# Paged attention: weights turned and values issued one group later, maximum behind four key pairs, two value buffers, ninth key slice on all column groups

**Profile.** One profiled execution on the slowest core, in us unless ns is written; L12 is line 12 of the kernel. 1 busy time (PEld: TensorE's weight loads), 2 busy tenths in 40 slices (PEclk: granted clock), 3 DMA queues, 4 the chain that ended last, 5 costly groups with the idle time before them and its releaser, 6 DMA issues.

```text
span 1928.2 us, 34850 instructions
## 1 busy us (share of the span) xinstructions
PE 1828.8 (95%) x15046; PEld 1588.4 (82%) x15046; DVE 1226.9 (64%) x1575; ACT 569.7 (30%) x962; POOL 571.0 (30%) x392
## 2 busy tenths in 40 slices
PE   7999999898899999999998899999999999999999
PEld 6988889885565334448997699999999999999998
DVE  5597885565677977875432756882576276375475
ACT  5232321343544454552121531210021011011026
POOL 2221222240000334423224533332333333333530
PEclk9999999998999999999999999999999999999999
DMA  7121221141000988843124511111111211211202
GB/s 242 45 56 35 56 57 45 39 136 33 1 1 1 365 319 313 333 173 132 33 81 143 182 55 44 56 28 50 55 40 41 60 42 34 61 44 37 84 23 91
DMA packets 162310, 176.75 MB, mean 92 GB/s; under 512 B 21983, under 2 KB 146933, under 8 KB 157773
## 3 DMA queue, kind: packets, MB, share of 16 engines
q1 hardware_dynamic: 146240, 93.54, 16.5%
q0 software_dynamic: 7168, 75.50, 10.3%
q10 hardware_dynamic: 8750, 5.49, 1.0%
HBM read 161.33 MB, written 13.27 MB: 91 GB/s over the span
## 4 chain that ended last, share of the span: by engine, by line
PE 74%; DVE 18%; ACT 4%; issue 3%; DMA 1%; POOL 1%; SPq 0%; ACTq 0%; DVEq 0%; POOLq 0%
PE PS L777 17%; PE PS L779 17%; PE PS L778 17%; PE PS L1068 4%; PE PS L814 4%; PE PS L1101 3%; DVE Sst L1942 2%; PE PS L1009 2%; DVE ct L2371 2%; PE PS L987 2%; PE PS L1083 1%; PE PS L1058 1%; DVE small L2134 1%; DVE ct L2391 1%; PE PS L965 1%
## 5 line engine op out<-in xcount | busy, mean ns | idle before, releaser
L715 POOL CAST whi<-wraw 128x1024 fp32r<-128x1024 f32 (+4 forms) x142 | 138.8, 978 | 924.7 <-PE PS L779 868.7
L777 PE MATMUL PS<-BH,whi 128*128 128x344 f32 x1152 | 368.9, 320 | 0.0
L778 PE MATMUL PS<-BL,whi 128*128 128x344 f32 x1152 | 367.1, 319 | 0.0
L779 PE MATMUL PS<-BH,wlo 128*128 128x344 f32 x1152 | 367.0, 319 | 0.0
L717 POOL TENSOR_TENSOR wlo<-wraw,whi 128x1024 fp32r<-128x1024 f32 (+4 forms) x142 | 312.8, 2203 | 11.4
L778 PEld LDWEIGHTS PS<-BL,whi 128*128 128x128 f32 x1152 | 216.2, 188 | 0.5 <-issue 0.5
L777 PEld LDWEIGHTS PS<-BH,whi 128*128 128x128 f32 x1152 | 216.2, 188 | 0.5 <-issue 0.5
L779 PEld LDWEIGHTS PS<-BH,wlo 128*128 128x128 f32 x1152 | 216.2, 188 | 0.0
L777 PE MATMUL PS<-XH,whi 128*128 128x344 f32 x528 | 179.0, 339 | 3.4 <-DVE XL L1830 3.4
L2282 DVE TENSOR_TENSOR XT<-PS,XT 128x1032 f32<-128x1032 f32 x48 | 59.2, 1233 | 181.2 <-PE PS L779 181.1
L778 PE MATMUL PS<-XL,whi 128*128 128x344 f32 x528 | 170.8, 323 | 0.0
(11 more groups left out here) (438 smaller groups left out, 3678.3 us busy)
## 6 DMA issues: line engine op xcount, KB each, us to landing
wraw<-in_w_up_dram SPq DMA_DIRECT2D x44, 512.0 KB, 3.9
wraw<-in_w_in_dram SPq DMA_DIRECT2D x20, 512.0 KB, 4.1
wraw<-in_w_down_dram SPq DMA_DIRECT2D x24, 256.0 KB, 2.9
wraw<-in_w_down_dram SPq DMA_DIRECT2D x16, 320.0 KB, 3.2
xt_kept<-XT SPq DMA_DIRECT2D x1, 4128.0 KB, 12.6
XT<-xt_kept SPq DMA_DIRECT2D x1, 4128.0 KB, 13.8
xstage<-in_x_prompt_dram SPq DMA_DIRECT2D x8, 512.0 KB, 9.9
wraw<-in_w_out_dram SPq DMA_DIRECT2D x8, 512.0 KB, 4.8
```

The lines of the kernel that those rows point to most:

```text
L715: gp.tensor_copy(hi, raw).then_inc(w_hi_done, 1)
L777: pe.matmul(out, wh[:, t, 0:m], hi[:, tile(t), s], start=(t == first), stop=False)
L778: pe.matmul(out, wh[:, t, 0:m], low, start=False, stop=False)
L779: ins = pe.matmul(out, wl[:, t, 0:m], hi[:, tile(t), s], start=False, stop=(t == last))
```

**Starting point.**

| what | value |
|---|---|
| time, median of 3 runs | 1927.96 us (1922.22 to 1928.49) |
| the profiled execution's own time | 1930.02 us |
| its span in the trace | 1928.2 us |
| TensorE matmul busy | 1828.8 us (95%) |
| VectorE busy | 1226.9 us (64%) |
| ScalarE busy | 569.7 us (30%) |
| GpSimd busy | 571.0 us (30%) |
| mean DMA rate over the span | 92 GB/s |
| granted TensorE clock | 0.986 |

**Computes.**

```python
q_lat = jnp.einsum('bthn,lhn->bthl', q_nope, w_uk)
s_past = (jnp.einsum('bthl,bpl->bhtp', q_lat, ckv_past)
          + jnp.einsum('bthr,bpr->bhtp', q_rope, krope_past))
...
p = jax.nn.softmax(s, axis=-1).astype(c_kv.dtype)
lat = (jnp.einsum('bhtp,bpl->bthl', p[..., :P], ckv_past)
       + jnp.einsum('bhts,bsl->bthl', p[..., P:], c_kv))
```

**Modification.** On TensorE the turn of group g moves from the slices of group g+1 to those of group g+2, and its values from behind the slices of g+1 to behind the slices of g+2; the last two groups are finished after the loop. On VectorE the maximum of group g comes behind all four key pairs of group g+1 and no longer between the third and the fourth. On ScalarE the copies follow that order, the exponential comes last in a step, and its releases count on a semaphore of their own (`ps`). The value tiles `Og` get a second buffer, used by sequences in turn. The ninth latent-or-rotary slice (s = 8), which ran as four matmuls of 512 columns on one column group, becomes sixteen of 128 columns on all four column groups. The diff, without the declarations of the semaphore and a wait at the end:

```diff
@@ -159,10 +159,12 @@
         rc1, rk1, KRT1, KPT1, KPT2, qlatR, qlat, qr = place(
             XT0, W0, *page(1), ("KRT1", [P, 512], F32), *[(f"KPT{n}", [P, 1024], F32) for n in (1, 2)],
             ("qlatR", [P, 2 * KV * 2, NS, H], F32), ("qlat", [P, KV, NS, H], F32), ("qr", [P, NS, H], F32))
-        Oacc, sel32, rc2, rk2, rc3, rk3, KPT3, KPT4 = place(
-            A0, A1, ("Oacc", [P, NS, KVL + 4], F32), ("sel32", [P, 32], F32), *page(2), *page(3), *[(f"KPT{n}", [P, 1024], F32) for n in (3, 4)])
+        Oacc, sel32, rc2, rk2, rc3, rk3, KPT3, KPT4, Og0 = place(
+            A0, A1, ("Oacc", [P, NS, KVL + 4], F32), ("sel32", [P, 32], F32), *page(2), *page(3), *[(f"KPT{n}", [P, 1024], F32) for n in (3, 4)],
+            ("Og0", [P, NG, KVL], F32))
         pieces, rk4 = place(R1, Q0, ("pieces", [P, 4, 512], F32), ("rk4", [P, GP, ROPE], F32))
-        rc4, Og = place(V1, B1, ("rc4", [P, GP, KVL], F32), ("Og", [P, NG, KVL], F32))
+        rc4, Og1 = place(V1, B1, ("rc4", [P, GP, KVL], F32), ("Og1", [P, NG, KVL], F32))
+        Og = [Og0, Og1]
         rc, rk = [rc0, rc1, rc2, rc3, rc4], [rk0, rk1, rk2, rk3, rk4]
         KPT, KRT = [KPT0, KPT1, KPT2, KPT3, KPT4], [KRT0, KRT1]
         wukT = at("wukT", [P, H, KVL], F32, XT0 + (GP * (KVL + ROPE) + 512) * 4)
@@ -485,17 +487,20 @@
             use(("pp", g, 1), [2, 3], "s")
 
         plan_parts(0)
-        use(("ps", 0), [4], "s")
+        use(("ps", 0), [4], "ps")
         for g in range(GT):
-            use(("gpt", g), [7], "s")
+            if g:
+                use(("gpt", g - 1), [7], "s")
             if g + 1 < GT:
                 plan_parts(g + 1)
-            else:
-                use("m1", [4], "v")
-                use("m2", [0], "v")
-            use(("go", g), [6], "s")
+            if g:
+                use(("go", g - 1), [6], "s")
             if g + 1 < GT:
-                use(("ps", g + 1), [4 + (g + 1) % 2], "s")
+                use(("ps", g + 1), [4 + (g + 1) % 2], "ps")
+        use(("gpt", GT - 1), [7], "s")
+        use("m1", [4], "v")
+        use("m2", [0], "v")
+        use(("go", GT - 1), [6], "s")
         use("fin", [6, 7], "v")
         use("lt", [6], "v")
         use("oT", [7], "v")
@@ -688,9 +693,10 @@
 
             eng.wait_ge(seq_wd, b + 1)
             emptied(eng, ("go", NG * b + NG - 1))
-            step(eng.tensor_tensor(Og[:, :, :], Og[:, :, :], wgt.unsqueeze(2).broadcast_to([P, NG, KVL]), ALU.mult))
-            step(eng.tensor_tensor(Og[:, 0:2, :], Og[:, 0:2, :], Og[:, 2:4, :], ALU.add))
-            eng.tensor_tensor(Oacc[:, b, 0:KVL], Og[:, 0, :], Og[:, 1, :], ALU.add).then_inc(seq_o, 1)
+            og = Og[b % 2]
+            step(eng.tensor_tensor(og[:, :, :], og[:, :, :], wgt.unsqueeze(2).broadcast_to([P, NG, KVL]), ALU.mult))
+            step(eng.tensor_tensor(og[:, 0:2, :], og[:, 0:2, :], og[:, 2:4, :], ALU.add))
+            eng.tensor_tensor(Oacc[:, b, 0:KVL], og[:, 0, :], og[:, 1, :], ALU.add).then_inc(seq_o, 1)
 
 
         @block.gpsimd
@@ -1065,14 +1071,20 @@
                         j = 32 * (s % 4)
                         for r in range(4):
                             q4 = slice(32 * r, 32 * r + 32)
-                            ins = pe.matmul(PS[j:j + H, r, :], qlatR[q4, 2 * n + l, b, :], kp[q4, l * 512:l * 512 + 512],
-                                            start=(s < 4), stop=(s > 4), skip_group_check=True, tile_position=(32 * r, j))
-                            if n == 3 and l == 1 and r % 2:
+                            if s < 8:
+                                ins = pe.matmul(PS[j:j + H, r, :], qlatR[q4, 2 * n + l, b, :], kp[q4, l * 512:l * 512 + 512],
+                                                start=(s < 4), stop=False, skip_group_check=True, tile_position=(32 * r, j))
+                                continue
+                            for c in range(4):
+                                ins = pe.matmul(PS[32 * c:32 * c + H, r, c * P:c * P + P], qlatR[q4, 2 * n + l, b, :],
+                                                kp[q4, l * 512 + c * P:l * 512 + c * P + P], start=False, stop=True,
+                                                skip_group_check=True, tile_position=(32 * r, 32 * c))
+                            if r % 2:
                                 end(ins)
                     if n < 3:
                         ins.then_inc(kp_used, 1)
-                    if n == 2 and g:
-                        turn_weights(g - 1)
+                    if n == 2 and g > 1:
+                        turn_weights(g - 2)
 
             def sum_scores(g):
                 key = ("ps", g)
@@ -1109,12 +1121,15 @@
                 if g + 1 < GT:
                     part_scores(g + 1)
                 else:
-                    turn_weights(g)
-                    pe.wait_ge(seq_w, NS)
-                    turn("m1", [nmS])
-                group_values(g)
+                    turn_weights(g - 1)
+                if g:
+                    group_values(g - 1)
                 if g + 1 < GT:
                     sum_scores(g + 1)
+            turn_weights(GT - 1)
+            pe.wait_ge(seq_w, NS)
+            turn("m1", [nmS])
+            group_values(GT - 1)
             order = [4, 5, 6, 7, 0, 1, 2, 3]
 
             def out_tiles(c, tiles):
@@ -1602,7 +1617,7 @@
                     full(act, ("gpt", g - 2))
                 act.activation(Ps[g % 2][:, :].rearrange("p (t r c) -> p r t c", t=4, r=4),
                                bank(("ps", g)).rearrange("p (r t c) -> p r t c", t=4, r=4), ACT.Exp, bias=nmax[:, g:g + 1], accum_out=lsum[:, g:g + 1])\
-                   .then_inc(freed["s"], 1)
+                   .then_inc(freed["ps"], 1)
 
             def sequence_weights(b):
                 act.wait_ge(seq_w, b + 1)
@@ -1616,28 +1631,36 @@
                 src = MO[:, t, :] if t < 4 else HGO[:, t - 4, :]
                 act.activation(CHi[:, t, :], src, ACT.Copy).then_inc(cat_hi, 1)
 
-            parts_out(0)
-            group_exp(0)
-            for g in range(GT):
+            def weights_out(g):
                 full(act, ("gpt", g))
                 if g >= 2:
                     full(act, ("go", g - 2))
                 copy_out(("gpt", g), PTs[g % 2][:, :, :].rearrange("p n k -> p (n k)"), bank(("gpt", g)))
+
+            def values_out(g):
+                b = g // NG
+                if g % NG == 0 and b > 1:
+                    act.wait_ge(seq_o, b - 1)
+                copy_out(("go", g), Og[b % 2][:, g % NG, :], bank(("go", g))[:, 0:KVL])
+
+            parts_out(0)
+            for g in range(GT):
+                if g:
+                    weights_out(g - 1)
                 if g + 1 < GT:
                     parts_out(g + 1)
-                else:
-                    cat_high(0), cat_high(1)
-                    act.wait_ge(c_new, 1)
-                    act.activation(wnew[:, 0:H], wnew[:, 0:H], ACT.Exp).then_inc(c_exp, 1)
-                    act.wait_ge(c_diff, 2)
-                    act.activation(fac, fac, ACT.Exp).then_inc(c_fac, 1)
-                if g % NG == 0 and g:
-                    act.wait_ge(seq_o, g // NG)
-                copy_out(("go", g), Og[:, g % NG, :], bank(("go", g))[:, 0:KVL])
-                if g + 1 < GT:
-                    group_exp(g + 1)
-                    if g % NG == NG - 2:
-                        sequence_weights(g // NG)
+                if g:
+                    values_out(g - 1)
+                group_exp(g)
+                if g % NG == NG - 1:
+                    sequence_weights(g // NG)
+            weights_out(GT - 1)
+            cat_high(0), cat_high(1)
+            act.wait_ge(c_new, 1)
+            act.activation(wnew[:, 0:H], wnew[:, 0:H], ACT.Exp).then_inc(c_exp, 1)
+            act.wait_ge(c_diff, 2)
+            act.activation(fac, fac, ACT.Exp).then_inc(c_fac, 1)
+            values_out(GT - 1)
             cat_high(2), cat_high(3)
             full(act, "oT")
             emptied(act, "oT")
@@ -2222,13 +2245,11 @@
             for g in range(GT):
                 if g + 1 < GT:
                     turn_rope_keys(g + 1)
-                    for n in range(3):
+                    for n in range(4):
                         turn_key_pair(g + 1, n)
                 if g and g % NG == 0:
                     sequence_total(g // NG - 1)
                 group_max(g)
-                if g + 1 < GT:
-                    turn_key_pair(g + 1, 3)
             full(ve, "m1")
             step(ve.tensor_reduce(nMx, bank("m1")[0:NS, 0:P].rearrange("p (j h) -> p h j", j=4), AX, ALU.min))
             take_now(ve.scalar_tensor_tensor(out=nMx[:, 0:H], in0=snew, scalar=-1.0, in1=nMx[:, 0:H], op0=ALU.mult, op1=ALU.min))
```

More of the change, by code:

```diff
@@ L218, in build_program @@
         psum_full = {"d": sem("dense_full"), "r": sem("rec_full")}
-        freed = {n: sem(f"freed_{n}") for n in ("v", "s", "ms", "rv", "rs")}
+        freed = {n: sem(f"freed_{n}") for n in ("v", "s", "ms", "ps", "rv", "rs")}
```

(5 more changed lines are left out.)

**Effect.** The edit cost 1.4% of the run time.

The changed kernel takes 1953.25 us (median of 6 runs, 1952.79 to 1958.55) against 1927.8 us of the kernel before (6 runs on the same chip): ratio 1.0141, 95% interval 1.0121 to 1.0161. It is 25 us slower; 1931 us was forecast, with a range up to 1946.

The account below looks back on a forecast made before the run. TensorE was taken to bound the paged stage; 3 us for the longer key pass plus 2 us for instructions, less 2 us in the drain, gave +3 us, 1931 us, with 1912 to 1946 holding 8 in 10.

Parts of the forecast that it names:

- 0.1 us more per group: Split ninth slice in the paged stage: its last quarter queues behind the eighth on one column group, 3 us over 32.
- 2 us for more instructions to fetch: TensorE in the paged stage: twelve more matmuls per group mean more instructions to fetch, estimated at 2 us of the 15.
- The two rivals: Paged stage: late refills, 0.4 us on 27 loads, 1940 us (slower 0.34); gaps as hidden waits, 1914 us (faster 0.33).
- The tail: End of the paged stage: a turn and values filled into the drain return about 2 us.
- The gaps were taken for late instructions: TensorE's issue gaps between groups in the paged stage: 15 us, late instructions that no reordering removes.
- frees little: Turn and values delayed a group: little gained, since matmuls sat idle before the turn only 0.6 us in all.
- The feared late pages: Page refills start a group later and pages become late: 0.4 us more on 27 loads, 1940 us; slower 0.34.

**Why the prediction was wrong.**

**The main cause is the ninth slice's split, through the 48 instructions it adds to each group on TensorE.** With the ninth slice put back on one column group and all else of the change kept, the kernel takes 1932.4 us instead of 1953.3; with the split alone, the kernel before goes from 1927.8 to 1948.3 us. The prediction had put the split at 5 us, 3 for a longer key pass and 2 for instructions, and had taken 2 us off for work filled into the end of the stage. In place of 3 + 2 - 2 the two traces show 11.6 us for the longer pass, 8.4 us for waits on instructions and 4.6 us more at the end.

**The term that was mis-sized: 0.1 us more per group** for a longer pass of the last key slices, 3 us in all. It is 0.40 us: an undisturbed group (one of the last, when no more pages are loaded) went from 6.49 to 6.89 us, which makes 29 x 0.40 = 11.6 us. With most page loads left out of both kernels, they differ by 16.4 us, this and the 4.6 us at the end. The reason given for the term, a last quarter queuing behind the eighth slice on its column group, was wrong too: that queuing is in the trace, but it is over before the group's last pieces start, and with the pieces kept off that column group the group took 6.95 us. What the traces show is a window. Of what is issued behind the turn, the first 32 pairs of weight load and matmul were taken in, and went ahead wherever their tile of the array was free. Of those beyond, one started when the eighth slice's first pass had ended, the rest after its second (a float32 matmul runs as two passes). With sixteen pieces the pass has 40 pairs, so the last row group's eight come late. With three pieces per row group it has 32 and its length did not change (1.55 us against 1.58 before). With twelve matmuls of two columns instead, it again had 40, and the group took 7.53 us. The Trainium skill (TensorE: Matmul & The Clock Gate, the specification table) gives TensorE a queue of 64 entries with a partial reorder window; the 32 pairs counted here, 64 instructions, agree.

**The second mis-sized term: 2 us for more instructions to fetch.** It is 8.4 us: beyond the longer pass, the mean group rose by 0.69 - 0.40 = 0.29 us over 29 groups. The idle stretches of TensorE for which the profile names no cause but issue come with the page loads: with most of them left out, the kernel before takes 1908.9 us and 6.50 us per group, with TensorE busy for 46.00 of 46.00 us. They are waits for late instructions. They end at instructions that lie multiples of 256 apart in TensorE's program, 1.2 to 1.6 us after a packet of 16384 bytes of the instruction queue landed; in the 29 groups they make 16.5 us in the kernel before (19 of 32 blocks late) and 25.4 us in the changed one (22 of 38). Six more blocks went with 8.9 us more of waits. With most page loads left out, all blocks but the first landed at least 1.9 us ahead of use. While pages load, the mean group followed the number of TensorE instructions rather than the length of the pass: 7.23 to 7.28 us at 280 and 296 instructions per group, 7.56 at 312, 7.76 to 7.92 at 328, although the undisturbed groups of the kernels with 328 range from 6.89 to 7.53 us. So the longer pass and the waits do not add up in every kernel: with the twelve near-empty matmuls, whose groups take 7.53 us anyway, the waits for late blocks are only 4.4 us. The Trainium skill (Runtime: NRT & Kernel Launch, Instruction fetch mechanics) says that instructions come in blocks of 16 KiB (256 instructions) by a DMA queue of the sequencer's own and that crossing into the next one is mostly hidden. The traces agree on the blocks; that it is hidden holds here without page traffic only, and beside page loads at about 300 GB/s the measurement differs from the page.

**A slip in the count.** The prediction spread the 216.4 us between the values of two groups of the kernel before over 31 groups. There are 30: 7.21 us each, and 21.7 us of gaps, not 15. That made the gaps look smaller than they were. The two rivals' times are each about 1 us off their terms (1928 + 27 x 0.4 is 1939 us, not 1940, and 1928 - 15 is 1913, not 1914), which changes nothing.

**The tail has the wrong sign.** The prediction counted 2 us back, for a turn and values that would fill the time in which the stage drains. The weights of the output projection are loaded when the values of the group before the last are done; with turn and values a group late, these come 4.6 us behind the last slices, alone on TensorE. With this late order and no split, the tail is there in the trace; the time is 4.6 us up, but the ratio's interval (0.9997 to 1.0037) still allows no difference.

**What was right.** The gaps were taken for late instructions, which no reordering removes: the traces show that they are, and with the late order alone they stayed (18.0 us of waits for late blocks). That turning the weights and issuing the values a group later frees little: with that part of the change alone the mean group was 7.28 against 7.23 us. In the changed kernel the weight loads ahead of the turn still sat idle for 22.3 us, 26 times (25.6 us, 29 times before, 15.5 of them booked to the exponential), although their operand was ready a group earlier. The feared late pages did come: VectorE waits 23.5 us for them between 630 and 890 us in the changed kernel. With the late order and no split it waits 25.1 us there, and the mean group shows no cost.

**What to carry to other kernels.**

Splitting a matmul into smaller ones to fill idle column groups pays only if the pieces still fit the number of pairs of weight load and matmul that TensorE takes in while the first of them is unfinished, here 32, and if the extra instructions are free; count the pairs from the first slow matmul on before splitting. Where instructions and bulk loads run at the same time, price each added instruction from a stretch with that traffic, not from a quiet one. To tell whether a gap is a late block of instructions, count the instructions between gaps (here multiples of 256) and look for a packet of the instruction queue that landed just before each gap's end. When a stage is delayed by a step, look up which later transfer waits for its last item but one.

**What was not expected of the hardware.**

- Twelve matmuls of two columns on idle column groups cost a group 1.04 us (7.53 against 6.49) with no page traffic, because they pushed the last row group's 512-column matmul out of the first 32 pairs and behind the eighth slice; each record of theirs lasted only 162 ns.
- While pages load at about 300 GB/s, 48 more TensorE instructions per group (17%) made a group 0.5 to 0.7 us longer, the longer pass included; with most of the loads left out, the changed kernel's mean group (6.92 us) was within 0.03 us of its undisturbed one.
- The instruction queue moved 126 packets instead of 120 over the whole kernel, 16384 bytes each: six packets more for 1535 more instructions. Beside the page loads most blocks came too late for TensorE to go on at once, 19 of 32 in the kernel before and 22 of 38 in the changed one, although a packet itself took about 1 us and a block of instructions lasts 5.3 to 5.8 us without page traffic.
